# A diffusion layer on one core: the seam between out projection and gate/up matmuls, rewritten in groups

### Which function is being tuned?

```python
out = jnp.concatenate([o, y], axis=-1) @ p['w_out']
...
s = s + g_a * _rmsnorm(out, p['norm_post_mix'])
h = _rmsnorm(s, p['norm_pre_ffn']) * (1.0 + sc_f) + sh_f
ff = (jax.nn.silu(h @ p['w_gate']) * (h @ p['w_up'])) @ p['w_down']
```

### What does the change do?

The out projection's loop becomes straight code over 14 tiles, and its raw tiles go round three places instead of two. A third split place is added, used by the first feed-forward tiles. The modulation tiles of this stage are loaded as 128 x 2 rows of 4 KB (two 1024-column blocks) instead of 8 KB rows, and summed in 32 instructions of 1024 columns instead of 64 of 512. The residual's load moves behind the out weights in its queue. Squares are summed per token into one column, the root is computed on two columns, and a diagonal matrix and a ones matmul turn it into rows. Scaling and residual go in groups of four row tiles, ScalarE scales the rows for the second norm ahead of its root, and the first two gate/up tiles are multiplied together, row by row.

```diff
-        W0, W = Phase("out0", 2, 1), Phase("out", 2, 7)
-        Fa0, Fa, Fb = Phase("ffa0", 4, 1, RAW_OF_4), Phase("ffa", 4, 5, RAW_OF_4), Phase("ffb", 4, 16, RAW_OF_4)
+        W0, W = Phase("out0", 2, 1), Phase("out", 14, 1)
+        Fa0 = Phase("ffa0", 4, 1, [2, 0, 1, 2], [0, 2, 1, 0])
+        Fa, Fb = Phase("ffa", 4, 5, RAW_OF_4, [1, 0] * 2), Phase("ffb", 4, 16, RAW_OF_4, [1, 0] * 2)
...
+            def token_sums(bank, squared, first, last):
+                for t in range(2):
+                    done = pe.matmul(bank[:, t:t + 1], squared[:, t * P:(t + 1) * P], ONES[:, 0:1], start=(first and t == 0),
+                                     stop=last, skip_group_check=True)
+                return done
+            def token_rows(n, bank):
+                pe.wait_ge(r_diag, 2 * n)
+                for t in range(2):
+                    last = pe.matmul(bank[:, t * P:(t + 1) * P], ONES, rdiag2[:, t], start=True, stop=True)
+                last.then_inc(r_rows, 1)
...
-            with pe.Fori(0, W.iters) as i:
-                out_tiles(W, i, 2)
+            for j in range(W.n):
+                out_tile(j)
+            sums = [macc_o[:, n] for n in range(4)]
+            column_sums(pe, HEAD_PIECES + 32, sums, G[2], 0, 4)
             sum_squares(KT_N - 1, 1, False, True)
-            mod_column_sum(pe, HEAD_PIECES + 64, [macc_o[:, n] for n in range(4)], G[2])
+            column_sums(pe, HEAD_PIECES + 32, sums, G[2], 4, 16).then_inc(macc_used, 1)
+            token_rows(1, G[5])
             for k in range(KT_N):
-                pe.wait_ge(s2_sq, k + 1)
-                pe.matmul(G[1][:, :SEQ], ONES, osq[:, k % 2], start=(k == 0), stop=(k == KT_N - 1)).then_inc(s2_sum, 1)
+                pe.wait_ge(s2_sq, k // 4 + 1 if k < 12 else k - 8)
+                token_sums(G[3], xsq2[:, k % 8], k == 0, k == KT_N - 1).then_inc(s2_sum, 1)
+            token_rows(2, G[4])
...
-            ff_tiles(Fa0, 0, 0)
+            tile_ready(pe, Fa0, 0, 1)
+            pe.wait_ge(ff_act, 1)
+            for k in range(KT_N):
+                pe.wait_ge(h2_lo, k + 1)
+                for j in range(2):
+                    last = mm_pair(pe, O[j], Fa0.split[j], k, h2[:, k], h2h[:, k], k == 0, k == KT_N - 1)
+                    if k == KT_N - 1:
+                        last.then_inc(w_used, 1)
+            ff_tiles(Fa0, 0, 0, 2)
...
+            def out_last(j):
+                m = KT_N - 2 + j
+                tile_done(act, W, 0, W.n - 2 + j)
+                act.wait_ge(wo_sum, m - 1)
+                act.activation(osq[:, j], O[j][:, :SEQ], ACT.Square).then_inc(wo_sq, 1)
+                act.copy(ot[:, m], O[j][:, :SEQ])
+                act.sem_inc(wo_free, 1)
+                refill(act, split_hi, W, 0, W.n - 2 + j)
+            def h2_scaled(k0, k1):
+                for k in range(k0, k1):
+                    last = act.activation(h2f[:, k], xres[:, k], ACT.Copy, scale=scal2[:, 1, k:k + 1])
+                last.then_inc(h2_s, 1)
...
+            tile_done(v, W, 0, W.n - 2)
+            split_lo(v, *first_ff)
+            out_pieces(v, 15, 16)
+            split_lo(v, *second_ff)
+            v.wait_ge(wo_sum, KT_N)
+            token_rms(G[0], 1)
+            split_half(0)
             modulation(v, 0, 4, HEADS, G[2])
...
-            newton(v, r2[:, 0], r2[:, 1], r2[:, 2])
...
+            for k0 in range(0, KT_N, 4):
+                v.tensor_tensor(ot[:, k0:k0 + 4], ot[:, k0:k0 + 4], mid(G[5][:, :SEQ], 4), mulv)
+                v.drain()
+                for k in range(k0, k0 + 4):
+                    v.scalar_tensor_tensor(out=xres[:, k], in0=ot[:, k], scalar=scal2[:, 0, k:k + 1], in1=xres[:, k],
+                                           op0=mulv, op1=addv).then_inc(post1, 1)
+            split_half(1).then_inc(lo_ready, 1)
             v.wait_ge(s2_sum, KT_N)
+            token_rms(G[3], 2)
+            v.wait_ge(r_rows, 2)
...
+            h2_rms(0)
+            for g in range(4):
+                if g < 3:
+                    h2_rms(g + 1)
+                h2_rest(g)
...
+            by_pairs = A["w_mod_t"].rearrange("(c g) p (h f) -> g h p c f", g=4, h=2)
...
-                g.dma_start(mtile_o[t % 2][:], A["w_mod_t"][32 + t]).then_inc(mtile_landed[t % 2], 16)
+                c, k = 8 + 2 * (t // 8), t % 8
+                g.dma_start(mtile_o[t % 2][:].rearrange("p (c f) -> p c f", c=2), by_pairs[k // 2, k % 2][:, c:c + 2])\
+                    .then_inc(mtile_landed[t % 2], 16)
...
+            stream(W)
             tile_done(sp, HT, 0, HT.n - 1)
             sp.wait_ge(hy_p, 8)
             sp.dma_start(xres[:], A["xres_t"]).then_inc(res_in, 16)
-            stream(W)
```

More of the change, by code:

```diff
@@ L96, in refill @@
             t = self.tile(p, i, j)
-            return [self.at(u) for u in range(t + 1, min(t + 3, self.total)) if self.release[u] == t]
+            return [self.at(u) for u in range(t + 1, min(t + 4, self.total)) if self.release[u] == t]
         found = None
@@ L100, in refill @@
             t = self.tile(p, n, j)
-            ahead = [u - t for u in range(t + 1, t + 3) if self.release[u] == t]
+            ahead = [u - t for u in range(t + 1, min(t + 4, self.total)) if self.release[u] == t]
             if found is None:
@@ L167, in build @@
         wlo = [at(f"w_lo{s}", 104 + 8 * s, [P, TILE], F32R) for s in range(SPLIT_SLOTS)]
+        whi.append(at("w_hi_extra", 156, [P, TILE], F32R))
+        wlo.append(at("w_lo_extra", 132, [P, TILE], F32R))
         lev = at("lev", 120, [P, 13, P], BF16)
@@ L248, in build @@
         ot = at("proj_out", 48, [P, KT_N, SEQ])
-        r2 = at("rms2", 164, [P, 3, SEQ])
+        r2 = at("rms2", 164, [P, 3, 2])
+        rdiag2 = at("rms2_diagonal", 165, [P, 2, P])
         osq = at("o_sq", 167, [P, 2, SEQ])
+        xsq2 = at("x_res_sq", 140, [P, 8, SEQ])
         h2f = at("h2_unshifted", 170, [P, KT_N, SEQ])
@@ L274, in build @@
         HT = Phase("heads_tail", 11, 1, [1, 0] * 5 + [1], [1, 0] * 5 + [1])
-        W0, W = Phase("out0", 2, 1), Phase("out", 2, 7)
-        Fa0, Fa, Fb = Phase("ffa0", 4, 1, RAW_OF_4), Phase("ffa", 4, 5, RAW_OF_4), Phase("ffb", 4, 16, RAW_OF_4)
-        DN = Phase("down", 24, 2)
+        W0, W = Phase("out0", 2, 1), Phase("out", 14, 1)
+        Fa0 = Phase("ffa0", 4, 1, [2, 0, 1, 2], [0, 2, 1, 0])
+        Fa, Fb = Phase("ffa", 4, 5, RAW_OF_4, [1, 0] * 2), Phase("ffb", 4, 16, RAW_OF_4, [1, 0] * 2)
+        DN = Phase("down", 24, 2, split=[1, 0] * 12)
         st = Stream([GA, H0, Hf, H, HT, W0, W, Fa0, Fa, Fb, DN])
@@ L317, in build @@
         wo_free, wo_sq, wo_sum, post1 = sem("out_bank_free"), sem("out_sq"), sem("out_sq_used"), sem("res_done")
+        r_diag, r_rows, h2_s = sem("rms2_diagonal_ready"), sem("rms2_rows"), sem("h2_scaled")
         s2_sq, s2_sum, h2_f, h2_hi, h2_lo = sem("res_sq"), sem("res_sq_used"), sem("h2_f32"), sem("h2_hi"), sem("h2_lo")
@@ L484, in build, with column_sums, mod_column_sum @@
         block = ctx.enter_context(nc.Block())
-        def mod_column_sum(pe, n, sums, bank):
+        def column_sums(pe, n, sums, bank, b0, b1):
             pe.wait_ge(mtile_done, n)
-            for b in range(4 * len(sums)):
+            for b in range(b0, b1):
                 last = pe.matmul(bank[:, SEQ + b:SEQ + b + 1], sums[b // 4][:, b % 4 * P:(b % 4 + 1) * P], ONES[:, 0:1],
                                  start=True, stop=True)
-            last.then_inc(macc_used, 1)
+            return last
+        def mod_column_sum(pe, n, sums, bank):
+            column_sums(pe, n, sums, bank, 0, 4 * len(sums)).then_inc(macc_used, 1)
         def inverse_pe(pe, h, u, step):
@@ L871, in _, with out_tile @@
             tail_pe(pe)
[L872 to L879, removed]
+            def out_tile(j):
+                tile_ready(pe, W, 0, j)
+                pe.wait_ge(wo_free, j + 3)
+                for k in range(KT_N):
+                    last = mm3(pe, O[j % 2][:, :SEQ], W.split[j], k, mh[:, k], ml[:, k], k == 0, k == KT_N - 1)
+                last.then_inc(w_used, 1)
+                sum_squares(j + 1, (j + 1) % 2, False)
@@ L881, in sum_squares @@
             def sum_squares(m, u, first, last=False):
                 pe.wait_ge(wo_sq, m + 1)
-                pe.matmul(G[0][:, :SEQ], ONES, osq[:, u], start=first, stop=last).then_inc(wo_sum, 1)
+                token_sums(G[0], osq[:, u], first, last).then_inc(wo_sum, 1)
+            def token_sums(bank, squared, first, last):
[3 more added lines that the diff above has]
+                return done
@@ L897, in ff_tiles @@
-            def ff_tiles(p, i, m0):
-                for j in range(4):
+                pe.wait_ge(s2_sq, k // 4 + 1 if k < 12 else k - 8)
+                token_sums(G[3], xsq2[:, k % 8], k == 0, k == KT_N - 1).then_inc(s2_sum, 1)
+            token_rows(2, G[4])
+            def ff_tiles(p, i, m0, j0=0):
+                for j in range(j0, 4):
                     tile_ready(pe, p, i, j)
@@ L902, in ff_tiles @@
                     for k in range(KT_N):
```

(120 more changed lines are left out.)

### What did one profiled run look like?

One profiled execution on the slowest core, in us unless ns is written; L12 is line 12 of the kernel. 1 busy time (PEld: TensorE's weight loads), 2 busy tenths in 40 slices (PEclk: granted clock), 3 DMA queues, 4 the chain that ended last, 5 costly groups with the idle time before them and its releaser, 6 DMA issues.

```text
span 1794.9 us, 28398 instructions
## 1 busy us (share of the span) xinstructions
PE 1681.7 (94%) x10354; PEld 1451.2 (81%) x10354; DVE 1171.1 (65%) x1749; ACT 722.8 (40%) x1163; POOL 117.4 (7%) x219
## 2 busy tenths in 40 slices
PE   4987999998999999999998499999999999999997
PEld 1246889897988899999998388888888888788786
DVE  3745678786878788677787755555555555655664
ACT  1344343434343443443333344444444444333331
POOL 2001011101010101000000000000000000110110
PEclk9989999999999999999999699999999999999998
DMA  9986243333424253522697034444444445877872
GB/s 344 393 322 217 101 142 127 132 137 110 147 96 161 75 182 102 181 95 95 234 339 288 28 142 185 187 187 187 187 187 187 187 187 193 280 241 241 272 244 99
DMA packets 76996, 334.12 MB, mean 186 GB/s; under 512 B 7962, under 2 KB 20309, under 8 KB 48416
## 3 DMA queue, kind: packets, MB, share of 16 engines
q1 hardware_dynamic: 58080, 257.97, 39.6%
q0 software_dynamic: 17952, 70.35, 10.9%
q10 hardware_dynamic: 864, 4.47, 0.7%
HBM read 328.56 MB, written 4.19 MB: 185 GB/s over the span
## 4 chain that ended last, share of the span: by engine, by line
PE 84%; DVE 6%; DMA 4%; ACT 3%; issue 1%; DVEq 1%; POOL 0%; ACTq 0%; SPq 0%; POOLq 0%
PE o L469 9%; PE g L469 9%; PE o L462 8%; PE o L463 8%; PE o L464 8%; PE o L470 5%; PE g L470 5%; PE g L550 2%; DVE w_lo L443 2%; PE g L545 2%; PE g L553 2%; ACT w_hi L437 2%; PE g L476 2%; PE o L476 2%; PE g L478 2%; PE g L477 2%
## 5 line engine op out<-in xcount | busy, mean ns | idle before, releaser
L443 DVE TENSOR_TENSOR w_lo<-w_raw,w_hi 128x2048 fp32r<-128x2048 f32 (+1 forms) x209 | 470.2, 2250 | 237.6 <-ACT w_hi L437 236.6
L437 ACT CAST w_hi<-w_raw 128x2048 fp32r<-128x2048 f32 (+1 forms) x209 | 392.0, 1875 | 342.5 <-PE o L464 176.1
L462 PE MATMUL o<-h_hi,w_hi 128*128 128x256 f32 (+1 forms) x896 | 304.3, 340 | 0.0
L463 PE MATMUL o<-h_lo,w_hi 128*128 128x256 f32 (+1 forms) x896 | 286.6, 320 | 0.0
L464 PE MATMUL o<-h_hi,w_lo 128*128 128x256 f32 (+1 forms) x896 | 286.3, 320 | 0.0
L469 PE MATMUL o<-h_hi_lo,w_hi 128*128 128x512 f32 x704 | 251.5, 401 | 12.6 <-DVE h_hi_lo L1832 12.6
L469 PE MATMUL g<-h_hi_lo,w_hi 128*128 128x512 f32 x704 | 249.8, 399 | 0.0
L470 PE MATMUL o<-h_hi_lo,w_lo 128*128 128x256 f32 x704 | 198.4, 282 | 0.0
L470 PE MATMUL g<-h_hi_lo,w_lo 128*128 128x256 f32 x704 | 197.7, 281 | 0.0
L464 PEld LDWEIGHTS o<-h_hi,w_lo 128*128 128x128 f32 x896 | 174.1, 194 | 12.3
L462 PEld LDWEIGHTS o<-h_hi,w_hi 128*128 128x128 f32 x896 | 174.7, 195 | 10.0 <-issue 2.5
(11 more groups left out here) (357 smaller groups left out, 2732.5 us busy)
## 6 DMA issues: line engine op xcount, KB each, us to landing
w_raw<-in_w_ff_t SPq DMA_DIRECT2D x88, 1024.0 KB, 5.2
w_raw<-in_w_heads_t SPq DMA_DIRECT2D x56, 1024.0 KB, 4.8
w_mod_raw<-in_w_mod_t SPq DMA_DIRECT2D x32, 1024.0 KB, 9.7
w_raw<-in_w_down_t SPq DMA_DIRECT2D x32, 1024.0 KB, 5.3
w_mod_piece_h<-in_w_mod_t POOLq DMA_DIRECT2D x112, 256.0 KB, 3.2
w_raw<-in_w_out_t SPq DMA_DIRECT2D x16, 1024.0 KB, 4.9
w_mod_tile_o<-in_w_mod_t POOLq DMA_DIRECT2D x16, 1024.0 KB, 6.3
w_mod_piece_d<-in_w_mod_t POOLq DMA_DIRECT2D x64, 256.0 KB, 5.0
```

Of the source, the lines that this page charges most:

```text
L437: e.copy(whi[p.split[j]][:, :n], raw[p.raw[j]][:, :n]).then_inc(hi_ready, 1)
L443: e.tensor_tensor(wlo[p.split[j]][:, :n], raw[p.raw[j]][:, :n], whi[p.split[j]][:, :n].bitcast(F32), ALU.subtract).then_inc(lo_ready, 1)
L462: e.matmul(o, a, xh, start=first, stop=False)
L463: e.matmul(o, a, xl, start=False, stop=False)
```

### How fast was the old version?

| what | value |
|---|---|
| median of 3 runs | 1791.27 us (1788.79 to 1792.77) |
| profiled execution, its own time | 1796.69 us |
| its span | 1794.9 us |
| mean granted TensorE clock | 0.969 |
| PE busy | 1681.7 us (94%) |
| DVE busy | 1171.1 us (65%) |
| ACT busy | 722.8 us (40%) |

### Did it help?

About level: a run takes 0.46% less time than it did.

The changed kernel takes 1785.41 us against 1794.36 us (medians of 20 runs each, taken together): ratio 0.9954, 95% interval 0.9935 to 0.9973, about 8.3 us faster. The forecast was 1777 us from 1770 to 1785; the direction held, the gain is little over half of it. The forecast counted from 1791.27 us, the median of three runs; the 20 runs put the kernel before 3.1 us higher, so 3.1 of the 8.4 us between 1777 and 1785.41 come from where it started, and the rest from the gain.

A forecast was written before the change was run, and what follows sets the result against it. The prediction took the seam behind the out projection, gate sums (until 981.42) to first gate/up matmul (1023.99), as the bound; its terms summed to 16 us, less 2 for new waits, giving 1777 us, range 1770 to 1785.

The forecast's parts named there:

- the out projection is worth about nothing: Out projection: TensorE busy for all 10.00 us at 930, so three raw places and the unrolled loop give about nothing.
- new waits: Whole change: 2 us taken off the 16 us sum of gains for waits that the change might add.
- The rival that the forecast named: Residual load behind out weights makes first gate/up weights late, ScalarE blocks; with slower out tiles about 1796 us; slower 0.05.
- The other half of the rival: Out tiles: instruction fetch of the unrolled code slows them by 1 us each; part of about 1796 us, slower 0.05.
- the tile pairs: First gate/up tiles: two tiles per row give TensorE work while VectorE feeds rows, 1 us gained.
- The last gate tile's sums: Seam's start: wider pieces and an earlier place in VectorE's order end them near 977 instead of 981.37, 4 us.
- From the column sums' end to the scaling: Seam, 5.8 us, mostly a root on 256 columns: a two-column root runs beside the column sums, 5 us gained.
- From the scaling to the end of the second sums: Seam: grouping overlaps squares, but 64 one-column passes take 14 us against 11.46, so 0 gained.
- Second root: Seam, 5.4 us from 1011.41 to 1016.84: put at 4 with the diagonal and its rows, 1.5 us gained.
- From the second scaling to the first gate/up matmul: Seam's end: 6.42 us of scaling before the first low half; scaled beforehand by ScalarE, one 1.2 us group does, 4.5 us.

### Why the prediction had the direction right and the gain too large

**The main cause of the outcome.** The change shortened the seam between the last out tile and the first gate/up matmul from 48.71 to 34.77 us, and lost 5.45 us of that in the out tiles ahead of it (102.05 to 107.50 us, from VectorE's split of the mixer's output on), because the gate tiles, the 1 MB tiles of modulation weights, were read in 4 KB rows and landed late. With nothing but the gate rows put back to 8 KB, the out tiles took 101.7 and 102.0 us in two executions, and the whole stretch from the split to the first gate/up matmul 135.4 and 136.3 us, against 142.3 in the changed kernel and 150.8 before. The ratio to the kernel before was 0.9864 (0.9844 to 0.9884) with them, against 0.9954 (0.9935 to 0.9973).

**The step that failed: "the out projection is worth about nothing".** The forecast saw TensorE busy for all of one 10 us window of the out tiles, with the DMA engines at 0.95, and took the stage for unchanged; the stage took 5.45 us more, where the whole forecast held 2 us for new waits. That is the reading to distrust: a busy TensorE and a high DMA share do not say who is about to wait. With 8 KB gate rows the share was higher still (0.98), and TensorE waited no more than 0.18 us ahead of the last out tile. The gate tiles were the transfer to look at. Before, VectorE had already waited for them six times, 8.3 us in all, 2.09 of these behind the last out tile; after the change the median to landing rose from 6.3 to 8.9 us, VectorE waited 21.2 us for them and 5.22 for one, the split of the last out tile's weights stood behind it in VectorE's order, and TensorE waited 3.76 us and started that tile at half clock. The forecast spoke of the gate tiles only as pieces that would be summed sooner, and gave the halved rows no price. It had the last one summed by 977 us, though in the kernel before that tile landed at 978.09 only, and so took an earlier landing for granted. The rows are not all of it: with 8 KB rows the median to landing was still 7.5 and 7.2 us, over the 6.3 before.

**The rival that the forecast named** was the residual's load, moved behind the out weights, making the first gate/up weights late. ScalarE did wait for such weights (0.53 and 1.90 us). But with the load put back ahead of the out weights the stretch fell by only 1.0 us, to 141.3: the wait ahead of the last out tile went, and the column sums waited 3.02 us for the last gate tile instead. With two raw places for the out weights instead of three VectorE's waits for gate tiles fell from 21.2 to 6.9 us and the out tiles took 101.7 us, but the last gate tiles were later still: the column sums waited 7.38 us and the stretch was 143.9. Either one alone moves the wait between the last tile and the column sums; neither takes it away. Both together, with 4 KB rows kept, were not run, so it is not shown that such rows would be late without them. The other half of the rival, out tiles slowed by the unrolled code, did not come: 101.7 us with 8 KB rows against 102.05 before.

**Why small rows come late** is not shown. The DMA engines' rate was only 2.5% lower with them (357 GB/s at a share of 0.94, against 366 at 0.98 with 8 KB rows). The run with 8 KB rows also laid each tile out as one block of memory, which was not tried apart. If the other queue's 8 KB rows take the larger share, then 4 KB rows for all loads should give the time back: they gave 138.4 us, a little over half of it, with gate tiles landing in 8.4 us (one execution).

The traces count 79049 packets with 4 KB gate rows and 77001 with 8 KB rows, 128 more for each gate tile, so that what the profile counts as a packet of it is half as large. The Trainium skill, "DMA: Bandwidth & Descriptors", section "Queues, rings and completion order", says that each DMA engine takes turns between its queues packet by packet. By that rule gate tiles with half as many bytes in a packet get fewer bytes per turn beside larger ones; the run with 4 KB rows everywhere neither confirms nor refutes it.

**The seam, term by term.** It was forecast 15 us shorter without the tile pairs, and was 13.9.

- The last gate tile's sums ended 6.09 us behind the last out tile, now 1.47: 4.6 us (forecast 4), and not only because the out tile itself was late: with 8 KB rows and that tile in time they ended 1.59 and 2.23 us behind it.
- From the column sums' end to the scaling 5.84 us, now 1.24: 4.6 us (forecast 5); the column sums with their start 0.3 us less.
- From the scaling to the end of the second sums 17.16 us, now 17.93: 0.8 lost (forecast 0).
- Second root 5.43 us, now 4.46: 1.0 gained (forecast 1.5).
- From the second scaling to the first gate/up matmul 7.15 us, now 2.89: 4.3 gained (forecast 4.5).
- Two gate/up tiles row by row 13.09 us, now 13.88: 0.8 lost (forecast 1 gained). They started at half clock, as before, and stayed there longer: the granted clock was 0.50 from 1020 to 1025 us, where TensorE was busy all 5.00 us.

**What carries the seam is the order, not the narrow roots.** With the sums and both roots wide again (256 columns) and all else as changed, the seam was 31.17 us, 3.6 us shorter still. The narrow second root saved 1.0 us, and its one-column sums cost 4.1. The first root, put beside the column sums and the weight split, makes up the last 0.4 us (9.06 us from the last out tile to the scaling wide, 9.49 narrow), but the wide one had the last gate tile's sums 2.0 us sooner against the out tile; an estimate from the rows takes some 1.7 us off its lead, and leaves a seam of about 33 us, still under 34.77. The parts of the order, groups of four and scaling by ScalarE ahead of the root, were not run one by one, nor were wide roots and 8 KB gate rows put together.

The narrow root's steps took 0.16 us each for 2 columns against 0.42 for 256, and a 1024-column product 1.22: nearly all of a 2-column step does not depend on its columns. The Trainium skill, "VectorE: DVE Perf Modes", section on the TRN2 errata, tells of a fixed extra cost of each instruction on SBUF operands; the 0.16 us agree with that.

### What carries over to other kernels?

Where the DMA engines are near full, look for the transfers that some engine already waits for, follow what stands behind that wait in its order of work, and price every change of their rows or their place; that TensorE is busy says nothing of how near the next wait is. When a wait disappears from one place, measure to a mark behind the whole seam: of the two runs that put back only the residual's load or only the two raw places, both cleared the wait ahead of the last tile, and one gained 1.0 us and the other lost 1.7. A serial seam is shortened by putting work beside other work; making it narrower paid here only as far as fixed costs and the clock allowed.

### What was not expected of the hardware?

Sixty-four one-column matmul passes kept TensorE busy for 13.81 us, two whole 5 us windows at 5.00, and the granted clock stayed at 0.50 (1.2 GHz) throughout; during 32 passes of 256 columns in the same place it reached the upper level, and they took 9.66 us. Busy time by itself did not raise the clock here.

Gate tiles of the same 1 MB took 8.9 us to land in 4 KB rows and 7.5 and 7.2 us in 8 KB rows, beside the same weight stream, and GpSimd's issue of one took 0.70 us instead of 0.54.
